# Gating the expert outputs as they leave PSUM and adding them to the rows in DRAM by an accumulating scatter

## The chip, the core and the metric

The kernel runs on one core of one Trainium2 chip, alone. The metric is the device time of one execution in microseconds (us). The kernel is written in float32, with products split into a high and a low part where they need the precision.

## What is computed

One layer of a decoder runs over 544 tokens: 512 prompt rows and 32 sample rows of 1024 channels. A mixer of three gated branches is added to the input and gives `h`. Then a mixture of experts is added to `h`, and a last RMS norm gives the output. The part that matters here is the mixture:

```
grp   = argmax(softmax(xn @ w_group + b_group))            # 4 groups
top2  = top_k(exp_logits inside grp, 2)                    # 8 experts each, 32 in all
gate  = grp_w * softmax(top2 values)                       # two gates for each token
for each expert e, each token t that chose it:
    hb = silu(xn[t] @ w_gate_e[e]) * (xn[t] @ w_up_e[e])   # 1024 -> 512
    y[t] += (hb @ w_down_e[e]) * gate                      # 512 -> 1024
out = final_norm(h + y)
```

## The kernel before, in words

The mixer takes about the first 467 us. It ends with `h` in SBUF as `x`, five chunks of 128 tokens (the last has 32), and SyncE stores each chunk to `h_rows` in DRAM. Then the router's logits, the choice of experts and the tables of the places are made on TensorE and VectorE, each step behind the one before.

The experts follow as a loop written out 32 times, one block of 64 tokens for each expert (`CAP`), with a loop behind it for blocks that overflow. A tile holds 64 tokens as 128 partitions of 512 channels: each token has two half rows. For expert `e`, GpSimd gathers the half rows from `h_rows` by an indirect DMA with the indices in `block_rows`; TensorE turns them (`turn_rows`); VectorE scales them (`take_rows`); TensorE makes gate and up products (`gate_up`); ScalarE and VectorE make the hidden rows (`silu`, `times_up`); TensorE turns these (`turn_hidden`) and makes the down product (`down`); ScalarE copies it out of PSUM into `yo` (`take_output`); GpSimd scatters `yo` by an indirect DMA into `expert_rows`, a DRAM tensor that has a place of its own for each of a token's two experts. Two buffers of `xg`, `yo` and the others alternate.

SyncE loads the weights, 6.29 MB for an expert, into three buffers. The load for expert `e` waits until the products of expert `e - 3` are done, so at most two experts are loaded ahead.

A slot of a block that no token uses has an index beyond `bounds_check` in the gather and in the scatter, and that half row is not moved.

When all scatters have landed, SyncE reads `expert_rows` back, two rows for each token (`y_place`). VectorE multiplies each by its gate and adds it to `x` (`last_sum`), GpSimd does the chunk of 32 rows; ScalarE squares and sums each row and takes the root; VectorE scales (`last_norm`); SyncE stores the outputs.

The index table is made on TensorE: a product of `at_place` (which place of a block an assignment takes) with `in_block`, which has four parts of 48 columns: gather row, scatter row, and the high and low part of the row's norm. VectorE turns the result into `block_rows`, and `routed` lets the other engines go.

Of the kernel before, what the change touches and what calls it, by code (L numbers as in the profile page):

```python
# [13 lines left out]
P = 128  # L14
# [30 lines left out]
def _columns(parts):  # L45
# [9 lines left out]
    ("expert", NE), ("group_of", NE), ("group", NG), ("place", P), ("block", NBLK), ("gather_row", 2 * NCH), ("scatter_row", 2 * NCH),  # L55
    ("valid", NCH), ("half", 1), ("rep", NS), ("steps", MAXB), ("further", NOVF), ("count", NG * 16), ("pad", 1),
# [3 lines left out]
def shape_constants():  # L60
# [36 lines left out]
def program(nc, d, out, ctx):  # L97
# [28 lines left out]
    block_rows = sb("block_rows", [P, 2 * NBLK], I32)  # L126
    idx_now = sb("idx_now", [P, 2], I32)
# [3 lines left out]
    def part(first, n):  # L131
        return area[:, first:first + n]
# [62 lines left out]
    xg = [part(E + s * 512, 512) for s in range(2)]  # L195
# [7 lines left out]

    def y_place(c):
        return part(c * 2 * D, 2 * D)
# [13 lines left out]
    rstd_low = scratch(1, 16)[:, 0, 8:8 + NCH]  # L219
    logits = scratch(NCH, NG + NE)  # L220
# [17 lines left out]
    empty = cand_b[:, 0:2].rearrange("p a b -> p (a b)")  # L238

    at_place = split("at_place", [P, 2 * NCH, P], E)[:]  # L240
    in_block = split("in_block", [P, 2 * NCH, 4 * NBLK], E + 2 * NCH * P)[:]
    compare_e = tiles(E + 2 * NCH * (P + 4 * NBLK), NOVF, NE)
    junk_h = bias_rows[:].rearrange("p h t -> p (h t)")
    assert 4 * T < 1 << 13 and 2 * NCH * (P + 4 * NBLK) + NOVF * NE <= KD * T
# [6 lines left out]
    y_dram = nc.dram_tensor("expert_rows", (T * 2 * 2, W), F32, kind="Internal").ap()  # L251
# [63 lines left out]
    h_stored = sem("h_stored")  # L315
    exp_in = sem("exp_in")
# [20 lines left out]
    idx_in = [sem(f"idx_in{s}") for s in range(2)]  # L337
    y_loaded = [sem(f"y_loaded{c}") for c in range(NCH)]
    summed = sem("summed")
    final_root = sem("final_root")  # L340
    final_done = sem("final_done")
    pool_summed = sem("pool_summed")
# [120 lines left out]
    def _(sp):  # L463
# [120 lines left out]
    def _(pe):  # L584
# [194 lines left out]
        for c in range(2 * NCH):  # L779
            last = pe.matmul(ps[:, 4, 0:4 * NBLK], at_place[:, c], in_block[:, c], start=(c == 0), stop=(c == 2 * NCH - 1))  # L780
# [60 lines left out]
    def _(act):  # L841
# [220 lines left out]
    def _(dve):  # L1062
# [10 lines left out]

        dve.wait_ge(mean_sq, 1)
# [328 lines left out]
        own(v.tensor_tensor(in_block[:, :, 0:NBLK], cand_b, wide(const["gather_row"].unsqueeze(2), [P, 2 * NCH, NBLK]), ALU.mult))  # L1403
        own(v.tensor_tensor(in_block[:, :, NBLK:2 * NBLK], cand_b, wide(const["scatter_row"].unsqueeze(2), [P, 2 * NCH, NBLK]), ALU.mult))
        for n, rstd in ((2, rstd_high[:].bitcast(F32)), (3, rstd_low)):
# [4 lines left out]

        own(v.tensor_tensor(compare_e, wide(further[:, 1:2], [P, NOVF, NE]),
# [5 lines left out]
        dve.wait_ge(product, N_T + 4)  # L1417
        rows = ps[:, 4, 0:2 * NBLK]
        v.tensor_copy(rstd_of[:], ps[:, 4, 2 * NBLK:3 * NBLK])
        own(v.tensor_scalar(empty, rows, 0.0, OFF, ALU.is_equal, ALU.mult))  # L1420
        v.tensor_tensor(rstd_of[:], ps[:, 4, 3 * NBLK:4 * NBLK], rstd_of[:], ALU.add)
        own(v.scalar_tensor_tensor(empty, empty, const["half"], rows, ALU.add, ALU.add))
        v.tensor_scalar(block_rows[:], empty, -2.0, None, ALU.add).then_inc(routed, 1)
# [30 lines left out]
        own(v.memset(stat[:, 95:96], EPS))  # L1454
        dve.wait_ge(norm_rows_loaded, 16)

        def last_sum(c):
            dve.wait_ge(y_loaded[c], 16)
            yr = y_place(c).rearrange("p (k n) -> p k n", k=2)
            own(v.scalar_tensor_tensor(x[:, c], yr[:, 0], gate_of[:, 0, c:c + 1], x[:, c], ALU.mult, ALU.add))  # L1460
            v.scalar_tensor_tensor(x[:, c], yr[:, 1], gate_of[:, 1, c:c + 1], x[:, c], ALU.mult, ALU.add).then_inc(summed, 1)  # L1461

        def last_norm(c):
# [5 lines left out]
        last_sum(0)  # L1469
        last_sum(1)  # L1470
        last_norm(0)
        last_sum(2)
        last_norm(1)
        last_sum(3)
        last_norm(2)
        last_norm(3)
        last_norm(4)

    @block.gpsimd
    def _(pool):  # L1480
# [42 lines left out]
        with pool.Fori(0, NOVF) as j:  # L1523
            with pool.If(n_over > j):
                pool.wait_ge(xg_turned, NE + j)
                pool.wait_ge(scattered[0], NE // 2 * 16 + j * 16)
                pool.sem_inc(waits_met, 1)
                g.tensor_copy(idx_now[:, 0:1], block_rows[:, bass.ds(NE + j, 1)]).then_inc(idx_in[0], 1)
                g.tensor_copy(idx_now[:, 1:2], block_rows[:, bass.ds(NBLK + NE + j, 1)]).then_inc(idx_in[1], 1)
                pool.wait_ge(idx_in[0], j + 1)  # L1530
                pool.sem_inc(waits_met, 1)
                gather(0, idx_now[:, 0:1])
                pool.wait_ge(idx_in[1], j + 1)
                pool.wait_ge(yo_ready, NE + j + 1)
                pool.sem_inc(waits_met, 1)
                scatter(0, idx_now[:, 1:2])

        pool.wait_ge(y_loaded[NCH - 1], 16)
        rows = y_place(NCH - 1)[0:NS].rearrange("p (k n) -> p k n", k=2)
        for k in range(2):  # L1540
            own(g.tensor_scalar(rows[:, k], rows[:, k], gate_of[0:NS, k, NCH - 1:NCH], None, ALU.mult))
            last = g.tensor_tensor(x[0:NS, NCH - 1], x[0:NS, NCH - 1], rows[:, k], ALU.add)
            if k == 0:
                own(last)
        last.then_inc(pool_summed, 1)
# [27 lines left out]
```

## Time and profile before

| | us |
|---|---|
| median of 3 runs (lowest to highest) | 1028.43 (1027.98 to 1028.86) |
| the profiled execution | 1027.61 |
| its span in the profile | 1025.8 |
| TensorE busy | 849.6 |
| VectorE busy | 349.4 |
| ScalarE busy | 199.2 |
| GpSimd busy | 89.3 |

The span is the time from the first to the last instruction of the profiled execution; its own time is a little longer. Busy times overlap, and their shares are averages over stages that have different limits. All transfers share sixteen DMA engines; their busy share is given by slices of the span.

### The profile page before, as it was taken

The numbers are of one execution on the slowest core, as the hardware profiler recorded it, in microseconds if no ns is written. First come the engines' busy times: TensorE is split into PE (matmuls) and PEld (weight loads), VectorE is DVE, ScalarE is ACT, GpSimd is POOL, SyncE is SP. The second block draws the span as 40 slices with busy tenths as digits, with TensorE's granted clock in tenths as the row PEclk, the third lists the DMA queues.
The fourth block names the chain that finished last, engine by engine and source line by source line (L and its number), as shares of the span: only waits on it lengthen the run. The fifth ranks groups of instructions, "written<-read, shape, count | busy, mean of one in ns | idle before, by whom it ended". The sixth has DMA issues, their size and how long they took to land.

```text
span 1025.8 us, 12405 instructions
## 1 busy us (share of the span) xinstructions
PE 849.6 (83%) x5199; PEld 582.1 (57%) x5199; DVE 349.4 (34%) x502; ACT 199.2 (19%) x304; POOL 89.3 (9%) x78
## 2 busy tenths in 40 slices
PE   1999999999999997996388898888878788787740
PEld 0899999999999997994133333323333223232310
DVE  3224856778777648125500000000000000000008
ACT  3421333222222353023011100100000001100003
POOL 2100000000000000000101111101101101011004
PEclk9999999999999998998599999999999989999995
DMA  9322222113133119737079999999999999999934
GB/s 276 107 83 83 83 83 81 42 50 128 62 107 121 42 54 357 292 124 292 17 282 420 420 420 419 419 418 420 419 418 420 421 419 421 420 419 419 412 137 194
DMA packets 73031, 262.18 MB, mean 256 GB/s; under 512 B 8359, under 2 KB 42307, under 8 KB 47840
## 3 DMA queue, kind: packets, MB, share of 16 engines
q1 hardware_dynamic: 67856, 252.46, 62.4%
q0 software_dynamic: 5120, 8.93, 2.4%
q8 instruction: 42, 0.69, 0.3%
q14 instruction: 13, 0.11, 0.0%
HBM read 256.09 MB, written 13.74 MB: 263 GB/s over the span
## 4 chain that ended last, share of the span: by engine, by line
PE 77%; DVE 11%; issue 6%; ACT 4%; DMA 2%; DVEq 0%; POOLq 0%; SPq 0%; ACTq 0%
PE ps L629 25%; PE ps L799 23%; PE ps L820 12%; PE ps L652 8%; PE ps L789 2%; PE ps L810 2%; DVE area L1438 2%; ACT area L1034 1%; DVE area L1113 1%; DVE xrows L1080 1%; ACT w_high L854 1%; DVE w_low L1100 1%; PE ps L600 1%; PE ps L714 1%; DVE xrows L1461 1%
## 5 line engine op out<-in xcount | busy, mean ns | idle before, releaser
L799 PE MATMUL ps<-area 128*64 128x512 f32 x1024 | 236.2, 615 | 29.8 <-issue 29.0
L799 PEld LDWEIGHTS ps<-area 128*64 128x64 f32 x1024 | 82.1, 141 | 181.5 <-issue 180.2
L629 PE MATMUL ps<-x_high,w_high 128*128 128x272 f32 x640 | 174.2, 290 | 0.6 <-DVE y_low L1258 0.6
L629 PE MATMUL ps<-x_low,w_high 128*128 128x272 f32 x640 | 173.3, 290 | 0.0
L1429 DVE TENSOR_TENSOR area<-ps,norm_cols 128x512 f32<-128x512 f32 x32 | 22.1, 692 | 432.3 <-PE ps L789 432.3
L820 PE MATMUL ps<-area 128*64 128x512 f32 x512 | 126.9, 641 | 14.8 <-ACT area L1034 14.8
L629 PE MATMUL ps<-x_high,w_low 128*128 128x272 f32 x640 | 133.1, 289 | 0.0
L629 PEld LDWEIGHTS ps<-x_high,w_high 128*128 128x128 f32 x640 | 121.1, 189 | 1.2 <-DVE w_low L1100 1.0
L629 PEld LDWEIGHTS ps<-x_low,w_high 128*128 128x128 f32 x640 | 121.2, 189 | 0.1
L1100 DVE TENSOR_TENSOR w_low<-area,w_high 128x2048 fp32r<-128x2048 f32 (+1 forms) x36 | 69.7, 1936 | 109.5 <-ACT w_high L854 109.5
L629 PEld LDWEIGHTS ps<-x_high,w_low 128*128 128x128 f32 x640 | 100.6, 189 | 0.0
L820 PEld LDWEIGHTS ps<-area 128*64 128x64 f32 x512 | 36.1, 146 | 83.5 <-issue 62.6
L854 ACT CAST w_high<-area 128x2048 fp32r<-128x2048 f32 (+1 forms) x37 | 60.1, 1625 | 116.0 <-PE ps L629 80.5
L1113 DVE SCALAR_TENSOR_TENSOR area<-area,param 128x512 f32<-128x512 f32 x120 | 81.0, 745 | 0.0
L1500 POOL DMA_INDIRECT area<-h_rows,block_rows x32 | 33.1, 1033 | 473.4 <-issue 471.0
L1505 POOL DMA_INDIRECT expert_rows<-area,block_rows x32 | 32.5, 1015 | 410.5 <-ACT area L1040 399.2
L1028 ACT ACTIVATE area<-ps,rstd_of 128x256 f32<-128x256 f32 x32 | 15.2, 474 | 235.7 <-PE ps L799 235.7
L629 PE MATMUL ps<-y_low,w_high 128*128 128x272 f32 x192 | 51.8, 289 | 0.0
L652 PE MATMUL ps<-w_high,m_high 128*128 128x256 f32 (+1 forms) x160 | 45.9, 287 | 7.1 <-DVE xrows L1177 7.1
L629 PE MATMUL ps<-y_high,w_high 128*128 128x272 f32 x192 | 51.8, 288 | 0.0
L810 PE MATMUL ps<-cst,area 128*128 128x128 f32 x64 | 16.1, 334 | 38.1 <-DVE area L1438 38.1
L652 PE MATMUL ps<-w_low,m_high 128*128 128x256 f32 (+1 forms) x160 | 46.0, 287 | 0.0
(229 smaller groups left out, 860.1 us busy)
## 6 DMA issues: line engine op xcount, KB each, us to landing
area<-in_w_gate_e SPq DMA_DIRECT2D x32, 2048.0 KB, 32.4
area<-in_w_up_e SPq DMA_DIRECT2D x32, 2048.0 KB, 34.1
area<-in_w_down_e SPq DMA_DIRECT2D x32, 2048.0 KB, 34.4
area<-in_w_in SPq DMA_DIRECT2D x22, 1024.0 KB, 5.1
area<-in_w_out SPq DMA_DIRECT2D x4, 1024.0 KB, 10.5
area<-expert_rows SPq DMA_DIRECT2D x4, 1024.0 KB, 9.7
xrows<-in_x_prompt SPq DMA_DIRECT2D x4, 512.0 KB, 4.9
area<-in_w_branch_pool SPq DMA_DIRECT2D x4, 512.0 KB, 3.3
```

The source lines that it names most:

```text
L629: last = pe.matmul(ps[:, 2 * r + half, 0:HT], w[:, k, c * P:(c + 1) * P], src[:, k, half * HT:(half + 1) * HT], start=(k == 0 and len(part ...
L652: last = pe.matmul(ps[0:rows, bank, s * 256:(s + 1) * 256], src[:, k, c * P:c * P + rows], w[:, k], start=(i == 0), stop=(i == len(terms) ...
L789: last = pe.transpose(ps[:, s, c * P:(c + 1) * P], v[:, :, c], ident)
L799: last = pe.matmul(ps[g * CAP:(g + 1) * CAP, 2 + s].rearrange("p (m f) -> p m f", m=2), xgT[s][:, k % 4, (k // 4) * CAP:(k // 4 + 1) * CAP ...
L810: last = pe.transpose(ps[:, 4 + s, c * P:(c + 1) * P], v[:, :, c], ident)
L820: last = pe.matmul(ps[g * CAP:(g + 1) * CAP, 6 + s], hT[s][:, k % 2, (k // 2) * CAP:(k // 2 + 1) * CAP], dn[w][:, k, g * W:(g + 1) * W], s ...
L854: s_.copy(w_high[s][:, 0:kt], wring[s][:, 0:kt]).then_inc(high_ready, 1)
L1100: v.tensor_tensor(w_low[s][:, 0:kt], wring[s][:, 0:kt], w_high[s][:, 0:kt].bitcast(F32), ALU.subtract).then_inc(low_ready, 1)
L1113: last = v.scalar_tensor_tensor(yc[:, q, 0:SEQ], cext[:, q, k:k + SEQ], w, yc[:, q, 0:SEQ], ALU.mult, ALU.add)
L1429: v.tensor_tensor(xgT[s].rearrange("p c (h t) -> p c h t", h=2), ps[:, s].rearrange("p (c h t) -> p c h t", c=4, h=2), wide(norm_cols[:].r ...
L1500: pool.indirect_dma_start(xg[s], None, h_dram.rearrange("t (h n) -> (t h) n", h=2), bass.IndirectOffsetOnAxis(ap=idx, axis=0), bounds_chec ...
L1505: pool.indirect_dma_start(y_dram, bass.IndirectOffsetOnAxis(ap=idx, axis=0), yo[s], None, bounds_check=4 * T - 1, oob_is_err=False).then_i ...
```

## The change

The output tile is multiplied by its gates when ScalarE takes it out of PSUM, and the scatter adds it to the rows of a second copy of `h`, in a DRAM tensor `sum_rows`. For that:

- SyncE stores `x` twice, to `h_rows` and to `sum_rows`.
- The table has a gather row, the norm's two parts, and, in a second product behind the indices, the gates' high and low part (`gate_slot`). One index serves for the gather and the scatter.
- The index of an unused slot points to a spare row behind the tokens, a different one for each partition. The gather's bound still leaves it out; the scatter's bound takes it.
- GpSimd waits before each scatter until the scatter before it has landed.
- At the end SyncE reads the rows of `sum_rows` into `x`, and ScalarE and VectorE norm them. `last_sum` and GpSimd's sums are gone. The square root's table is asked for ahead of the wait.
- The gathered tiles `xg` move to other places of SBUF.

```diff
-        c[:, CONST["gather_row"].start + k * NCH:][:, :NCH] = (2 * token + 2) * (token < T)
-        c[:, CONST["scatter_row"].start + k * NCH:][:, :NCH] = (4 * token + 2 * k + 2) * (token < T)
+        c[:, CONST["row"].start + k * NCH:][:, :NCH] = (2 * token + 2) * (token < T)
+
+    c[:, CONST["unused_row"]] = (2 * T + 2 + p - (p >= CAP))[:, None]
...
-    xg = [part(E + s * 512, 512) for s in range(2)]
+    xg = [bias_rows[:].rearrange("p h t -> p (h t)"), pool_w[:].rearrange("p g n -> p (g n)")]
...
-    y_dram = nc.dram_tensor("expert_rows", (T * 2 * 2, W), F32, kind="Internal").ap()
+    sum_dram = nc.dram_tensor("sum_rows", (T + CAP, D), F32, kind="Internal").ap()
...
             sp.dma_start(h_dram[c * P:c * P + n], x[0:n, c]).then_inc(h_stored, 16)
+            if c == NCH - 1:
+
+                for a in range(NCH):
+                    n = chunk_rows(a)
+                    sp.dma_start(sum_dram[a * P:a * P + n], x[0:n, a]).then_inc(sum_stored, 16)
...
-        y_rows = y_dram.rearrange("(t f) n -> t (f n)", f=4)
-        for c in (4, 0, 1, 2, 3):
+        for c in range(NCH):
             n = chunk_rows(c)
-            sp.dma_start(y_place(c)[0:n], y_rows[c * P:c * P + n]).then_inc(y_loaded[c], 16)
+            sp.dma_start(x[0:n, c], sum_dram[c * P:c * P + n]).then_inc(y_loaded[c], 16)
...
-            last = pe.matmul(ps[:, 4, 0:4 * NBLK], at_place[:, c], in_block[:, c], start=(c == 0), stop=(c == 2 * NCH - 1))
+            last = pe.matmul(ps[:, 4, 0:3 * NBLK], at_place[:, c], in_block[:, c, 0:3 * NBLK], start=(c == 0), stop=(c == 2 * NCH - 1))
+        last.then_inc(product, 1)
+        pe.wait_ge(gates_in, 1)
+        for c in range(2 * NCH):
+            last = pe.matmul(ps[:, 5, 0:2 * NBLK], at_place[:, c], in_block[:, c, 3 * NBLK:], start=(c == 0), stop=(c == 2 * NCH - 1))
         last.then_inc(product, 1)
...
-            s_.copy(yo[s], ps[:, 6 + s]).then_inc(yo_ready, 1)
-
-        act.wait_ge(routed, 1)
+            s_.activation(yo[s], ps[:, 6 + s], ACT.Identity, scale=gate_slot[:, bass.ds(e, 1)]).then_inc(yo_ready, 1)
+
+        act.wait_ge(routed, 2)
...
+        s_.activation(stat[:, 140:141], stat[:, 95:96], ACT.Sqrt)
         for c in range(NCH):
             n = chunk_rows(c)
-            act.wait_ge(*((summed, c + 1) if c < NCH - 1 else (pool_summed, 1)))
+            act.wait_ge(y_loaded[c], 16)
...
         def scatter(s, idx):
-            pool.indirect_dma_start(y_dram, bass.IndirectOffsetOnAxis(ap=idx, axis=0), yo[s], None,
-                                    bounds_check=4 * T - 1, oob_is_err=False).then_inc(scattered[s], 16)
+            pool.indirect_dma_start(sum_dram.rearrange("t (h n) -> (t h) n", h=2), bass.IndirectOffsetOnAxis(ap=idx, axis=0), yo[s], None,
+                                    bounds_check=2 * T + P - 1, oob_is_err=True, compute_op=ALU.add).then_inc(scattered[s], 16)
...
+        pool.wait_ge(sum_stored, 16 * NCH)
         for e in range(NE):
             if e + 2 < NE:
                 pool.wait_ge(xg_turned, e + 1)
                 pool.sem_inc(waits_met, 1)
                 gather(e % 2, block_rows[:, e + 2:e + 3])
+            if e >= 1:
+
+                pool.wait_ge(scattered[(e - 1) % 2], ((e - 1) // 2 + 1) * 16)
             pool.wait_ge(yo_ready, e + 1)
             pool.sem_inc(waits_met, 1)
-            scatter(e % 2, block_rows[:, NBLK + e:NBLK + e + 1])
-
+            scatter(e % 2, block_rows[:, e:e + 1])
```

Where instructions stand, at three places. First GpSimd's program from the mixer's last piece (`w_low`) to the first scatters, before; the gathers are L1500 and the scatters L1505, and brackets name the semaphores that a row waits for:

```order
L1497 TENSOR_TENSOR w_low_52<-area,w_high_50 128x2048 [waits high_ready]
L1500 DMA area<-h_rows,block_rows 128x512 [waits routed,h_stored]
L1500 DMA area<-h_rows,block_rows 128x512
L1500 DMA area<-h_rows,block_rows 128x512 [waits xg_turned]
L1505 DMA expert_rows<-area,block_rows 2176x512 [waits yo_ready]
```

The same place after the change, where the gathers are L1501 and the scatters L1506:

```order
L1498 TENSOR_TENSOR w_low_52<-area,w_high_50 128x2048 [waits high_ready]
L1501 DMA bias_rows<-h_rows,block_rows 128x512 [waits routed,h_stored]
L1501 DMA pool_w<-h_rows,block_rows 128x512
L1501 DMA bias_rows<-h_rows,block_rows 128x512 [waits sum_stored,xg_turned]
L1506 DMA sum_rows<-area,block_rows 1216x512 [waits yo_ready]
L1501 DMA pool_w<-h_rows,block_rows 128x512 [waits xg_turned]
L1506 DMA sum_rows<-area,block_rows 1216x512 [waits scattered0,yo_ready]
```

Each scatter from the second on now waits for the one before it (`scattered0`, `scattered1`) as well as for its own tile, and the first ones wait for the second copy of the rows.

Second, VectorE's program at the tables, before: the last three of four products into `in_block`, the overflow list (L1411 to L1415), then the indices from PSUM:

```order
L1404 TENSOR_TENSOR in_block<-area,cst 128x10x48 [waits dve_step]
L1406 TENSOR_TENSOR in_block<-area,rstd_high 128x10x48 [waits dve_step]
L1406 TENSOR_TENSOR in_block<-area 128x10x48
L1411 TENSOR_TENSOR area<-area,cst 128x512
L1413 TENSOR_REDUCE area<-area 128x16 [waits dve_step]
L1414 TENSOR_SCALAR ovf<-area 128x16 [waits dve_step]
L1415 CAST ovf<-area 128x1 [waits dve_step]
L1419 COPY rstd_of<-ps 128x48 [waits product,dve_step]
L1420 TENSOR_SCALAR area<-ps 128x96
L1421 TENSOR_TENSOR rstd_of<-ps,rstd_of 128x48 [waits dve_step]
L1422 SCALAR_TENSOR_TENSOR area<-area,cst,ps 128x96
L1423 TENSOR_SCALAR block_rows<-area 128x96 [waits dve_step]
```

And after:

```order
L1413 TENSOR_TENSOR in_block<-area,cst 128x10x48 [waits dve_step]
L1415 TENSOR_TENSOR in_block<-area,rstd_high 128x10x48 [waits dve_step]
L1415 TENSOR_TENSOR in_block<-area 128x10x48
L1421 CAST gate_high<-gate_of 128x10
L1422 TENSOR_TENSOR area<-gate_of,gate_high 128x10 [waits dve_step]
L1425 COPY rstd_of<-ps 128x48 [waits product,dve_step]
L1426 TENSOR_SCALAR area<-ps,cst 128x48
L1427 TENSOR_TENSOR rstd_of<-ps,rstd_of 128x48 [waits dve_step]
L1428 SCALAR_TENSOR_TENSOR area<-area,cst,ps 128x48
L1429 TENSOR_SCALAR block_rows<-area 128x48 [waits dve_step]
L1431 TENSOR_TENSOR in_block<-area,gate_high 128x10x48
L1431 TENSOR_TENSOR in_block<-area 128x10x48
```

The scatter's product is gone, the overflow list has moved behind `block_rows` (it is L1433 to L1437 now), and the two gate products (L1431) stand between; the sums into `gate_slot` (L1440, L1441) follow the overflow list.

Third, VectorE's program at the end, before: the first two chunks' sums and the first norm (L1466, L1467):

```order
L1460 SCALAR_TENSOR_TENSOR xrows<-area,gate_of,xrows 128x1024 [waits y_loaded0,norm_rows_loaded,dve_step]
L1461 SCALAR_TENSOR_TENSOR xrows<-area,gate_of,xrows 128x1024 [waits dve_step]
L1460 SCALAR_TENSOR_TENSOR xrows<-area,gate_of,xrows 128x1024 [waits y_loaded1]
L1461 SCALAR_TENSOR_TENSOR xrows<-area,gate_of,xrows 128x1024 [waits dve_step]
L1466 RECIPROCAL stat<-stat 128x1 [waits final_root]
L1467 SCALAR_TENSOR_TENSOR xrows<-xrows,stat,area 128x1024 [waits dve_step]
```

And after, from the end of the overflow loop to the second norm:

```order
L1467 REGISTER_ALU
L1467 COMPARE_AND_BRANCH
L1476 RECIPROCAL stat<-stat 128x1 [waits final_root,norm_rows_loaded]
L1477 SCALAR_TENSOR_TENSOR xrows<-xrows,stat,area 128x1024 [waits dve_step]
L1476 RECIPROCAL stat<-stat 128x1 [waits final_root]
```

Of each chunk only the reciprocal and the last product are left there.

## Rows read from the trace of the kernel before

**Rows 1.** The page's 40 slices: DMA busy tenths.
```profile
DMA  9322222113133119737079999999999999999934
```

**Rows 2.** Busy time by stage: start:end, length, engines, then PEclk, DMA share, GB/s.
```profile
560.00:600.00 40.00, 35.09 (x156) 12.50 (x157) 3.25 (x6) 4.18 (x9) 6.12 (x6) 0.96 1.01 420
900.00:960.00 60.00, 50.06 (x214) 18.64 (x210) 4.33 (x8) 5.14 (x11) 7.04 (x7) 0.94 1.01 419
1000.00:1026.00 26.00, 0.00 (x0) 0.00 (x0) 21.58 (x18) 8.39 (x16) 11.22 (x4) 0.50 0.48 193
```

**Rows 3.** DMA queues and issues between 520 and 960 us.
```profile
q1 hardware_dynamic: 22864, 175.78, 96.2%
q0 software_dynamic: 4640, 8.04, 4.9%
...
expert_rows<-area,block_rows POOLq DMA_INDIRECT x29, 6.8
```

**Rows 4.** The scatters' line L1505, time from start to landing.
```profile
DMA to landing us min/median/max: 2.4/6.8/8.1
```

**Rows 5.** The chain that ended last, from 960 us: start, length, what.
```profile
975.81 1.63 issue
...
990.29 0.59 ACT area L1040
...
991.73 2.38 DMA expert_rows<-area,block_rows
...
994.18 0.35 SPq L574
...
994.58 6.65 DMA area<-expert_rows
...
1001.35 1.30 DVE xrows L1460
```

**Rows 6.** Order of time, from 1019 us: start, length, engine, line, operation.
```profile
1019.04 1.06 ACT L1057 ACTIVATE area<-xrows 128x1024 f32<-128x1024 f32 x1 [2.43 <-DVE xrows L1461]
...
1020.22 0.29 ACT L1058 ACTIVATE stat<-stat 128x1 f32<-128x1 f32 x1
1020.42 1.04 ACT L1057 ACTIVATE area<-xrows 32x1024 f32<-32x1024 f32 x1
1020.55 0.16 DVE L1466 RECIPROCAL stat<-stat 128x1 f32<-128x1 f32 x1
1020.75 1.28 DVE L1467 SCALAR_TENSOR_TENSOR xrows<-xrows,stat,area 128x1024 f32<-128x1024 f32 x1
...
1023.43 0.33 SPq L579 DMA_DIRECT2D out_y_sample<-xrows  x1
```

**Rows 7.** DMA issues of the last 34 us: count, KB each, us to landing.
```profile
area<-expert_rows SPq DMA_DIRECT2D x1, 256.0 KB, 3.3
```

**Rows 8.** The chain around the routing, as in rows 5.
```profile
498.41 0.67 DVE in_block L1404
...
499.10 1.24 DVE in_block L1406 x2
...
500.38 2.46 PE ps L780 x10
...
503.80 0.22 DVE block_rows L1423
...
505.03 2.94 DMA area<-h_rows,block_rows
```

**Rows 9.** VectorE in order of time between 500 and 510 us.
```profile
500.24 0.68 DVE L1411 TENSOR_TENSOR area<-area,cst 128x512 f32<-128x512 f32 x1
500.96 0.69 DVE L1413 TENSOR_REDUCE area<-area 128x16 f32<-128x512 f32 x1
...
509.34 0.69 DVE L1429 TENSOR_TENSOR area<-ps,norm_cols 128x512 f32<-128x512 f32 x1 [5.33 <-PE ps L789]
```

**Rows 10.** DMA busy tenths in 40 slices between 480 and 520 us.
```profile
DMA  9999500000000000000000000003510220000000
```

More of the change, by code:

```diff
@@ L54 @@
     ("ident", P), ("causal", P), ("before", P), ("ones", P), ("blocks", NS),
-    ("expert", NE), ("group_of", NE), ("group", NG), ("place", P), ("block", NBLK), ("gather_row", 2 * NCH), ("scatter_row", 2 * NCH),
-    ("valid", NCH), ("half", 1), ("rep", NS), ("steps", MAXB), ("further", NOVF), ("count", NG * 16), ("pad", 1),
+    ("expert", NE), ("group_of", NE), ("group", NG), ("place", P), ("block", NBLK), ("row", 2 * NCH),
+    ("valid", NCH), ("half", 1), ("unused_row", 1), ("rep", NS), ("steps", MAXB), ("further", NOVF), ("count", NG * 16), ("pad", 1),
 ])
@@ L237, in program @@
     both = scratch(5, 2 * NCH)
-    empty = cand_b[:, 0:2].rearrange("p a b -> p (a b)")
+    empty = scratch(1, NBLK)[:, 0]
     at_place = split("at_place", [P, 2 * NCH, P], E)[:]
-    in_block = split("in_block", [P, 2 * NCH, 4 * NBLK], E + 2 * NCH * P)[:]
-    compare_e = tiles(E + 2 * NCH * (P + 4 * NBLK), NOVF, NE)
+    in_block = split("in_block", [P, 2 * NCH, 5 * NBLK], E + 2 * NCH * P)[:]
+    compare_e = tiles(E + 2 * NCH * (P + 5 * NBLK), NOVF, NE)
     junk_h = bias_rows[:].rearrange("p h t -> p (h t)")
-    assert 4 * T < 1 << 13 and 2 * NCH * (P + 4 * NBLK) + NOVF * NE <= KD * T
+    assert 2 * T + P < 1 << 12 and 2 * NCH * (P + 5 * NBLK) + NOVF * NE <= KD * T
     const = {k: cst[:, v] for k, v in CONST.items()}
@@ L315, in program @@
     h_stored = sem("h_stored")
+    sum_stored = sem("sum_stored")
+    gates_in = sem("gates_in")
     exp_in = sem("exp_in")
@@ L336, in program @@
     yo_ready = sem("yo_ready")
-    idx_in = [sem(f"idx_in{s}") for s in range(2)]
+    idx_in = sem("idx_in")
     y_loaded = [sem(f"y_loaded{c}") for c in range(NCH)]
-    summed = sem("summed")
     final_root = sem("final_root")
     final_done = sem("final_done")
-    pool_summed = sem("pool_summed")
     block = ctx.enter_context(nc.Block())
@@ L1072, in wide @@
             return a.broadcast_to(shape)
+        dve.wait_ge(zeroed, 1)
+        v.memset(stat[:, 95:96], EPS)
         dve.wait_ge(mean_sq, 1)
@@ L1402, in _ @@
         own(v.tensor_tensor(cand_b, c10("block", NBLK), b10(4, NBLK), ALU.is_equal))
-        own(v.tensor_tensor(in_block[:, :, 0:NBLK], cand_b, wide(const["gather_row"].unsqueeze(2), [P, 2 * NCH, NBLK]), ALU.mult))
-        own(v.tensor_tensor(in_block[:, :, NBLK:2 * NBLK], cand_b, wide(const["scatter_row"].unsqueeze(2), [P, 2 * NCH, NBLK]), ALU.mult))
-        for n, rstd in ((2, rstd_high[:].bitcast(F32)), (3, rstd_low)):
+        own(v.tensor_tensor(in_block[:, :, 0:NBLK], cand_b, wide(const["row"].unsqueeze(2), [P, 2 * NCH, NBLK]), ALU.mult))
+        for n, rstd in ((1, rstd_high[:].bitcast(F32)), (2, rstd_low)):
             last = v.tensor_tensor(in_block[:, :, n * NBLK:(n + 1) * NBLK].rearrange("p (k c) b -> p k c b", k=2),
@@ L1409, in _ @@
         last.then_inc(tables_in, 1)
+        gate_row = gate_of[:].rearrange("p k c -> p (k c)")
+        own(v.tensor_copy(gate_high[:], gate_row))
+        own(v.tensor_tensor(gate_low, gate_row, gate_high[:].bitcast(F32), ALU.subtract))
+        dve.wait_ge(product, N_T + 4)
+        rows = ps[:, 4, 0:NBLK]
+        v.tensor_copy(rstd_of[:], ps[:, 4, NBLK:2 * NBLK])
+        own(v.tensor_scalar(empty, rows, 0.0, const["unused_row"], ALU.is_equal, ALU.mult))
+        v.tensor_tensor(rstd_of[:], ps[:, 4, 2 * NBLK:3 * NBLK], rstd_of[:], ALU.add)
+        own(v.scalar_tensor_tensor(empty, empty, const["half"], rows, ALU.add, ALU.add))
+        v.tensor_scalar(block_rows[:], empty, -2.0, None, ALU.add).then_inc(routed, 1)
+        for n, gate in ((3, gate_high[:].bitcast(F32)), (4, gate_low)):
+            last = v.tensor_tensor(in_block[:, :, n * NBLK:(n + 1) * NBLK], cand_b, wide(gate.unsqueeze(2), [P, 2 * NCH, NBLK]), ALU.mult)
+        last.then_inc(gates_in, 1)
         own(v.tensor_tensor(compare_e, wide(further[:, 1:2], [P, NOVF, NE]),
@@ L1415, in _ @@
         own(v.tensor_copy(ovf[:, NOVF:], further[:, 1, NE - 1:NE]))
[L1417 to L1423, printed above, removed]
+        dve.wait_ge(product, N_T + 5)
+        own(v.tensor_copy(gate_slot[:], ps[:, 5, 0:NBLK]))
+        v.tensor_tensor(gate_slot[:], ps[:, 5, NBLK:2 * NBLK], gate_slot[:], ALU.add).then_inc(routed, 1)
         def take_rows(e, s):
@@ L1452, in _ @@
                 times_up(NE + j, 0)
-        own(v.memset(stat[:, 95:96], EPS))
         dve.wait_ge(norm_rows_loaded, 16)
[L1457 to L1463, printed above, removed]
+        for c in range(NCH):
             n = chunk_rows(c)
@@ L1526, in _ @@
                 pool.wait_ge(scattered[0], NE // 2 * 16 + j * 16)
+                pool.wait_ge(scattered[1], NE // 2 * 16)
                 pool.sem_inc(waits_met, 1)
-                g.tensor_copy(idx_now[:, 0:1], block_rows[:, bass.ds(NE + j, 1)]).then_inc(idx_in[0], 1)
-                g.tensor_copy(idx_now[:, 1:2], block_rows[:, bass.ds(NBLK + NE + j, 1)]).then_inc(idx_in[1], 1)
-                pool.wait_ge(idx_in[0], j + 1)
+                g.tensor_copy(idx_now[:], block_rows[:, bass.ds(NE + j, 1)]).then_inc(idx_in, 1)
+                pool.wait_ge(idx_in, j + 1)
                 pool.sem_inc(waits_met, 1)
-                gather(0, idx_now[:, 0:1])
-                pool.wait_ge(idx_in[1], j + 1)
+                gather(0, idx_now[:])
                 pool.wait_ge(yo_ready, NE + j + 1)
                 pool.sem_inc(waits_met, 1)
[L1536 to L1545, printed above, removed]
+                scatter(0, idx_now[:])
 INPUTS = [
```

18 lines of the change are left out of this document (5 added, 13 removed).

## The prediction

> **What bounds the kernel now.** I read the page's DMA slices first. From 520 us to about 975 us the DMA engines are busy nine tenths or more in every slice [rows 1]. The table by stages says the same with a rate: in two stretches taken far apart the DMA share is 1.01 and the rate 419 to 420 GB/s, while TensorE works 35.09 of 40 us and 50.06 of 60 us [rows 2]. So TensorE has room in these 450 us and the DMA engines have none. At the end of the stretch the chain shows it directly: the last expert's gate and up product starts after 1.63 us of "issue" at 975.81, which is a wait for its weights [rows 5]. An expert's three matrices are 6.29 MB, 15.0 us at 419 GB/s. Whatever else the DMA engines do there moves the last weights later by its own length; a wait of TensorE, VectorE or ScalarE there costs nothing as long as it is shorter than its slack.
>
> The transfers beside the weights are on queue q0: between 520 and 960 us, 4.9% of the sixteen engines, 8.04 MB, for 29 gathers and 29 scatters [rows 3]. That is 21.6 us of all engines, 0.37 us and 139 KB for one. A full tile of 128 rows of 2 KB is 262 KB. The 139 KB are the used rows alone (1088 assignments of two halves over 32 blocks), so an unused row moves nothing now.
>
> The second thing that bounds it is the end. Nothing runs beside it: TensorE is at 0.00 in the last 26 us [rows 2]. The chain goes from the last output copy (990.29) to the scatter (2.38 us from 991.73), to SyncE at 994.18, to the first read of expert rows, 6.65 us, to VectorE from 1001.35 on [rows 5], and VectorE sums and norms until the last store is issued at 1023.43 [rows 6].
>
> **The end, after the change.** The read of 4.5 MB, the two multiply-adds for each chunk and GpSimd's part for the short chunk go; five reads of finished rows take their place, 2.2 MB. The first is 512 KB. 256 KB landed in 3.3 us [rows 7] and 256 KB more take 0.6 us at 419 GB/s, so 3.9 us after the 0.4 us from SyncE's wait to the transfer's start. The other chunks land 1.3 us apart. Per chunk, ScalarE takes 1.38 us (1019.04 to 1020.42) and VectorE's reciprocal and product 1.48 us (1020.55 to 1020.75, then 1.28) [rows 6]: VectorE is the slower, and both are slower than the reads. From SyncE's start: 0.4 + 3.9, then ScalarE's first chunk 1.5, five chunks on VectorE 7.3, and from the last product to the end of the span 2.4 (1023.43 to 1025.8), together 15.5 us where there are 31.6 now (994.18 to 1025.8). The end gives back 16.1 us. The square root's table load moves ahead of the first chunk, beside the last scatter. The copy that becomes a scaled one keeps its shape and I leave its 0.59 us [rows 5].
>
> **The start of the experts.** VectorE's chain to the row indices loses the table product of L1404, 0.69 us to the next start, and the table matmul has 144 columns for 192: its 2.46 us lose between nothing and a quarter, 0.6; I take 0.4 [rows 8]. The index arithmetic is over 48 columns for 96, 0.1 us. The DMA engines are idle at that point [rows 10] and the stretch begins with the first expert, so 1.2 us are gained in full, at least 0.7. The gates' tables are built behind the indices: two products like L1404 and ten matmuls over 96 columns, at most 0.67 + 0.67 + 2.46 = 3.8 us after the indices, while the first gathered rows land about 4.0 us after them (504.02 to 507.97) [rows 8]. VectorE's overflow list, two instructions of 0.68 and 0.69 us and two short ones, now stands behind the indices too; with the gates' tables and sums VectorE has some 3.6 us of work in the 5.3 us that it waits today before 509.34 [rows 9]. That is cover for all of it, with little to spare on TensorE: if the gates came late, the first expert would start late by the excess, under a microsecond.
>
> The second copy of the rows, 2.2 MB and five issues on SyncE, stands ahead of three weight loads. It takes 5.3 us of DMA; these loads are done by about 485 us and the engines then idle until the gathers [rows 10], so it hides.
>
> **The scatter.** Two things happen to it. Unused rows now go to spare rows beyond the tokens, so all 128 rows of each tile move: 262 KB for 139. And every row is added to what is there. The trace has no accumulating transfer, so I bound it. As plain rows a full tile takes 0.63 us (262 KB at 419 GB/s) to 0.70 us (0.37 scaled by bytes), 0.66 [rows 2, 3]; that is the lower end, since no row moves for less. An added row must be fetched from DRAM as well as from SBUF before it is written. A gather and a scatter, each with one fetch and one write, share the 0.37 us evenly as far as q0's sum tells, so an addition that costs the engine a second fetch is a gather and a scatter in one: 1.32 us. If fetch, fetch and write were each a pass of their own it would be three, 1.98 us; that is the upper end. I take 1.32, the nearest pair of rows. Some 30 scatters come before the last weights, so the stretch grows by 30 x (1.32 - 0.37) = 28.5 us; by 8.7 at the lower end and 48.3 at the upper.
>
> On the price of an addition, the Trainium skill (Collectives: The Full Stack, "Why ReduceScatter is half of AllGather") says that a DMA that adds issues two reads for each chunk on the same read ring and so runs at about half the rate of a copy, with measured 62.28 against 32.35 GB/s. By that ratio, 1.93, a full tile would be an estimated 1.27 us and the stretch 27 us longer; no run here shows it yet.
>
> The last scatter stands in the open: 1.0 us more of engine time and a fetch from DRAM ahead of its write, between nothing and the 2.94 us that a whole gather takes to land when the engines are idle [rows 8]; I take 1.5 us for both.
>
> GpSimd now waits, ahead of each scatter, until the one before has landed. Behind that wait stand the scatter and the gather for the expert after next. A scatter lands within 8.1 us [rows 4], 11 with a fetch on top, against 15 us for an expert: hidden.
>
> **Sum.** The profiled execution took 1027.6 us, span 1025.8 and 1.8 around it; the median of the runs is 0.8 higher, 1028.4. On the median: -1.2 (start) + 28.5 (scatters in the stretch) - 16.1 (end) + 1.5 (last scatter) = +12.7, so 1041 us.
>
> **Rivals.**
> - *An addition costs the engines no more than a copy* (the fetch from DRAM goes beside the next packet's write). For it: an engine's fetches and writes can overlap, and the trace shows only their sum. Against: weights and indirect rows move at the same rate per engine whichever way they go, as if one path carried all (q1 175.78 MB in 96.2%, q0 8.04 MB in 4.9% with its small packets) [rows 3]. Then -1.2 + 8.7 - 16.1 + 0.3 = -8.3, 1020 us: faster. This is the case on the other side; it decides below about 0.9 us a tile, 1.4 times the plain price, where 30 x 0.53 us eat the 16 us of the end.
> - *An addition costs three passes or more*: -1.2 + 48.3 - 16.1 + 2.5 = +33.5, 1062 us. For it: nothing in the trace excludes it. Against: a write of a gathered row costs no pass of its own today.
> - *The scatters become a chain.* If an added tile took 20 us to land, GpSimd would hold every expert for 5 us beyond the 15, and 31 of them would add 155 us, about 1180. It decides from 15 us on; the longest landing today is 8.1.
>
> **Chances.** Two fetches 0.50 (1041, by itself 1031 to 1050, as the price of a tile lies between 1.0 and 1.6 us); a price near the copy's 0.29 (1020, reaching up to 1030); three passes 0.17; a chain 0.04. A measurement of this kernel tells about 0.2%, 2 us, from no change. The copy-price case reaches into the 4 us around no change with 0.03 and is faster by more with 0.26; all the others are slower, 0.71. For the range I leave out the chain and the outer part of the two side cases: 1019 to 1062.
>
> **What would show it.** Right: the rate of the weight queue between 530 and 980 us falls under 419 GB/s with the DMA share still at 1; q0's share goes from 4.9% to about 10%; the last gate and up product starts some 27 us later; SyncE's first read of sums to the end of the span takes 15 to 16 us. Wrong: q0's share about 6 to 7% (a copy's price), or 13% and more (three passes); "POOLq" waits between scatters as long as an expert (a chain); a first expert that starts later than before.

## The result and the profile after

The changed kernel takes 1038.38 us, the median of 4 runs (1037.27 to 1039.40), against 1028.24 for the kernel before beside it: 1.0098 times, 95% interval 1.0080 to 1.0115. It is slower by 10.1 us where 12.7 were forecast, and it lies within the range. The profiled execution has a span of 1036.8 us where it had 1025.8: 11.0 us more.

I split these 11.0 us at the same four places in both traces: the first weight load that waits for an expert (SyncE's load of expert 3), the start of the last expert's gate and up product, ScalarE's last output, and SyncE's first read of rows at the end. The first and the last are in the timelines below, the others on the chain. The cuts are at the same places in both, but the last of them need not lie on the path: in the changed kernel it does not, as the chain at the end shows.

| stage | before | after | forecast change | measured change |
|---|---|---|---|---|
| to the first load in the stretch | 519.27 | 519.64 | -1.2 | +0.4 |
| from there to the last gate and up product | 458.2 | 481.4 | +28.5 | +23.2 |
| that product to ScalarE's last output | 12.8 | 12.8 | 0 | 0 |
| last output to SyncE's first read | 3.9 | 6.5 | +1.5 | +2.6 |
| that read to the end of the span | 31.6 | 16.4 | -16.1 | -15.2 |

The DMA queues of the changed kernel between 520 and 960 us, to be read beside [rows 3] (queue, packets, MB, share of sixteen engines; then the scatters' median time to landing):

```profile
q1 hardware_dynamic: 21653, 166.43, 90.6%
q0 software_dynamic: 6150, 11.00, 11.2%
...
sum_rows<-area,block_rows POOLq DMA_INDIRECT x28, 9.3
```

The weight queue moved 166.4 MB where it moved 175.8, in the same 440 us, and q0's share is 11.2% where it was 4.9%: 49.3 us of all engines instead of 21.6. 28 gathers at the 0.37 us of before are 10.4 of these, so one addition of a full tile takes 38.9 / 28 = 1.39 us of engine time. The forecast had 1.32. Engine time is the time that the packets took, summed over the sixteen engines and divided by sixteen.

The same two queues in the stretch itself, from the first load to the last product, before (458.2 us) and after (481.4 us):

```profile
q1 hardware_dynamic: 23733, 182.44, 95.9%
q0 software_dynamic: 4720, 8.17, 4.8%
```

```profile
q1 hardware_dynamic: 23692, 182.15, 90.6%
q0 software_dynamic: 6640, 11.89, 11.0%
```

The scatters' line of the changed kernel (duration of GpSimd's instruction in ns, idle time of GpSimd until ScalarE's output, time to landing), to be read beside [rows 4]:

```profile
L1506 POOL DMA_INDIRECT sum_rows<-area,block_rows x32: 1552/1587/1622, 529.7 to 1015.4; - x32
...
  ACT area L1047: 405.6, 31
...
DMA to landing us min/median/max: 5.0/9.3/10.5
```

GpSimd waited for ScalarE, 405.6 us in 31 waits, and no wait for a scatter is listed. The longest landing is 10.5 us, under the 15 of an expert. So the wait for the scatter before costs nothing in the stretch.

The chain at the end of the changed kernel, as in [rows 5], and the same time in order, as in [rows 6]:

```profile
998.51 2.49 issue
...
1013.84 0.49 ACT area L1047
...
1024.41 1.28 ACT L1061
...
1025.91 1.05 ACT area L1065 x2
```

```profile
1015.36 1.55 POOL L1506 DMA_INDIRECT sum_rows<-area,block_rows  x1 [13.68 <-ACT area L1047]
1020.38 2.34 SPq L577 DMA_DIRECT2D xrows<-sum_rows  x5
1024.41 1.28 ACT L1061 ACT_TABLE_LOAD   x1 [9.89 <-issue]
...
1034.44 0.33 SPq L582 DMA_DIRECT2D out_y_sample<-xrows  x1
```

TensorE still waits for weights (2.49 us of issue ahead of the last product at 1001.00). The last scatter starts at 1015.36 and SyncE reads at 1020.38. A surprise is on ScalarE: its table load, which the change meant to place beside the scatter, stands at 1024.41, after 9.89 us in which ScalarE did no work. In program order the loop for overflowing blocks, 16 turns with a branch each, stands ahead of it. Between the last output and the table load the chain runs through this loop on ScalarE and not through the scatter and the read, so here the loop ends last.

The start, on the chain of the changed kernel, to be read beside [rows 8]:

```profile
499.85 2.42 PE ps L783 x10
...
503.20 0.19 DVE block_rows L1429
...
504.57 2.38 PE ps L787 x10
...
509.50 10.12 PE ps L806 x32
```

The table product of 144 columns takes 2.42 us, that of 96 columns 2.38, and that of 192 columns took 2.46: ten of them cost nearly the same at these three widths. The indices come at 503.39 instead of 504.02. The gain does not arrive: the first gate and up product begins 0.6 us earlier, at 509.50 instead of 510.09, and takes 10.12 us. In the kernel before, on the same chain, it took 9.17:

```profile
510.09 9.17 PE ps L799 x32
```

The reason is the granted clock (PEclk, the third column from the end of the stage table: 0.50 is 1.2 GHz, 1.00 is 2.4 GHz). Before:

```profile
513.00:514.00 1.00, 1.00 (x4) 0.24 (x2) 0.00 (x0) 0.00 (x0) 0.00 (x0) 0.50 0.00 0
514.00:515.00 1.00, 1.00 (x6) 0.28 (x4) 0.00 (x0) 0.00 (x0) 0.00 (x0) 0.87 0.00 0
515.00:516.00 1.00, 1.00 (x6) 0.28 (x4) 0.00 (x0) 0.00 (x0) 0.00 (x0) 1.00 0.00 0
```

and after the change:

```profile
514.00:515.00 1.00, 1.00 (x6) 0.30 (x4) 0.00 (x0) 0.00 (x0) 0.00 (x0) 0.50 0.00 0
515.00:516.00 1.00, 1.00 (x6) 0.18 (x4) 0.00 (x0) 0.00 (x0) 0.00 (x0) 0.71 0.00 0
516.00:517.00 1.00, 1.00 (x8) 0.41 (x6) 0.00 (x0) 0.00 (x0) 0.00 (x0) 1.00 0.00 0
```

The clock rises between 514 and 515 us in the one and between 515 and 516 us in the other, so the product runs at the lower level for some 4 us before and some 6 us after. Why it rises later when the product starts earlier is not shown. SyncE's first load of the stretch, which waits for this product, follows it; before and after:

```profile
519.27 0.37 SPq L501 DMA_DIRECT2D area<-in_w_gate_e  x1
```

```profile
519.64 0.37 SPq L500 DMA_DIRECT2D area<-in_w_gate_e  x1
```

### The profile page after: what moved, and what is told of

It reads as the page before. It is cut to its first block, busy times and chain, and to the rows that moved or that the text cites. A ratio compares the mean times of both kernels' runs of the same rounds, so it can differ in the third digit from the quotient of the medians.

```text
span 1036.8 us, 12423 instructions
## 1 busy us (share of the span) xinstructions
PE 855.0 (82%) x5209; PEld 586.1 (57%) x5209; DVE 335.7 (32%) x499; ACT 202.1 (19%) x305; POOL 96.8 (9%) x74
## 4 chain that ended last, share of the span: by engine, by line
PE 76%; DVE 10%; issue 9%; ACT 4%; DMA 0%; ACTq 0%; DVEq 0%
PE ps L632 25%; PE ps L806 23%; PE ps L827 13%; PE ps L655 8%; PE ps L796 2%; PE ps L817 2%; DVE area L1456 1%; ACT area L1041 1%; DVE area L1123 1%; DVE w_low L1110 1%; DVE xrows L1090 1%; ACT w_high L861 1%; PE ps L603 1%; PE ps L717 1%; DVE xrows L1477 1%
## 5 line engine op out<-in xcount | busy, mean ns | idle before, releaser
L827 PE MATMUL ps<-area 128*64 128x512 f32 x512 | 130.1, 655 | 14.8 <-ACT area L1041 14.8
L1506 POOL DMA_INDIRECT sum_rows<-area,block_rows x32 | 50.8, 1586 | 416.4 <-ACT area L1047 405.6
L1035 ACT ACTIVATE area<-ps,rstd_of 128x256 f32<-128x256 f32 x32 | 15.2, 474 | 252.5 <-PE ps L806 252.4
L1501 POOL DMA_INDIRECT bias_rows<-h_rows,block_rows x16 | 16.9, 1059 | 467.7 <-issue 467.7
L1047 ACT ACTIVATE area<-ps,gate_slot 128x512 f32<-128x512 f32 x32 | 22.0, 687 | 133.3 <-PE ps L827 133.3
L817 PE MATMUL ps<-cst,area 128*128 128x128 f32 x64 | 16.1, 334 | 38.1 <-DVE area L1456 38.1
## 6 DMA issues: line engine op xcount, KB each, us to landing
area<-in_w_in SPq DMA_DIRECT2D x22, 1024.0 KB, 5.1
area<-in_w_out SPq DMA_DIRECT2D x4, 1024.0 KB, 10.5
```

The costliest lines, as they stand in the source:

```text
L817: last = pe.transpose(ps[:, 4 + s, c * P:(c + 1) * P], v[:, :, c], ident)
L827: last = pe.matmul(ps[g * CAP:(g + 1) * CAP, 6 + s], hT[s][:, k % 2, (k // 2) * CAP:(k // 2 + 1) * CAP], dn[w][:, k, g * W:(g + 1) * W], s ...
L1047: s_.activation(yo[s], ps[:, 6 + s], ACT.Identity, scale=gate_slot[:, bass.ds(e, 1)]).then_inc(yo_ready, 1)
L1506: pool.indirect_dma_start(sum_dram.rearrange("t (h n) -> (t h) n", h=2), bass.IndirectOffsetOnAxis(ap=idx, axis=0), yo[s], None, bounds_ch ...
```

## Experiments

The first four came from one chip and share their runs of the kernel before, 1028.66 us (1028.24 beside the changed kernel). The first three and the changed kernel make a square: write or add, all rows or used rows.

**Write instead of add, all rows.**

```diff
-                                    bounds_check=2 * T + P - 1, oob_is_err=True, compute_op=ALU.add).then_inc(scattered[s], 16)
+                                    bounds_check=2 * T + P - 1, oob_is_err=True).then_inc(scattered[s], 16)
```

> The changed kernel with a scatter that writes instead of adding; all 128 rows of a tile still move. Its sums are left out, so its output is not the layer's. Theory A (an addition costs the DMA engines a second fetch for each row): a tile falls from the 1.4 us of engine time that the profile shows to about 0.66, the stretch of the weights shrinks by 10 to 15 us and the last scatter by 2, so 1021 to 1027 us. Rival B (the unused rows are the whole cost, an addition is as cheap as a copy): 1036 to 1038. Rival C (the wait for the scatter before is the cost): 1036 to 1038.

It took 1020.44 us, 0.9922 (0.9907 to 0.9937), just under what was expected. Its queues between 520 and 960 us:

```profile
q1 hardware_dynamic: 22508, 173.01, 94.4%
q0 software_dynamic: 4640, 11.63, 6.7%
```

6.7% of 440 us are 29.5 us; less 29 gathers at 0.37 that leaves 0.65 us for a full tile that is written. Adding it takes 1.39 us, 2.1 times as long. Rival B falls: without the addition 18 us go, though the same rows move. Rival C does not fall by this run alone, since a written tile also lands sooner (7.0 us in the median for 9.3); it falls with GpSimd's waits above, none of which is for a scatter.

**Add, used rows only.**

```diff
-                                    bounds_check=2 * T + P - 1, oob_is_err=True, compute_op=ALU.add).then_inc(scattered[s], 16)
+                                    bounds_check=2 * T - 1, oob_is_err=False, compute_op=ALU.add).then_inc(scattered[s], 16)
```

> The changed kernel with a scatter whose bound leaves out the unused slots, so it adds the used rows alone, 53% of them. Theory A: q0's engine time for a scatter falls to about 0.75 us, the stretch grows by 5 to 12 us over the kernel before where it grew by 23, and the whole takes 1020 to 1027 us, less than before. Rival B: a scatter costs 0.37 us as before the change, the stretch does not grow, 1012 to 1016. If leaving rows out saves nothing in an addition: 1037 to 1039.

It took 1024.80 us, 0.9964 (0.9951 to 0.9977): faster than the kernel before.

```profile
q1 hardware_dynamic: 22579, 173.58, 94.1%
q0 software_dynamic: 6305, 7.86, 7.4%
```

7.4% are 32.6 us, and a tile with its used rows takes 0.75 us, 54% of the full one. Rows that the bound leaves out cost an addition next to nothing on the engines: in the trace's list of packets such a row is one of 8 bytes that took 9 ns in the median, an added row one of 176 ns. On the clock the saving is smaller: from the first load to the last product it is 12.9 us less than with all rows added (468.5 for 481.4), where 30 tiles with 0.64 us less of engine time would make 19.

**Write, used rows only.** Both edits together.

> Both edits: writes the used rows alone. The sums are left out. Theories A and B alike: the stretch is as long as in the kernel before, only the shorter end is left, 1011 to 1015 us. Rival C (the wait ahead of each scatter holds the experts): over 1020.

It took 1014.35 us, 0.9860 (0.9845 to 0.9875).

```profile
q1 hardware_dynamic: 22873, 175.85, 96.1%
q0 software_dynamic: 4640, 8.04, 4.8%
```

The queues are those of the kernel before again, and from the first load to the last product it is 457.1 us where the kernel before had 458.2. Most of what is left, 14.3 us of the median, is the end: from ScalarE's last output to the end of the span it is 23.0 us here and 35.5 in the kernel before. The end of this run shows the loop once more:

```profile
993.95 2.47 SPq L577 DMA_DIRECT2D xrows<-sum_rows  x5
1000.56 1.28 ACT L1061 ACT_TABLE_LOAD   x1 [9.89 <-issue]
```

SyncE reads at 993.95, and ScalarE begins its table load only at 1000.56, 6.6 us later. As in the changed kernel, the loop ends last. In all four corners of the square the time from ScalarE's last output to the end of the span is 22.9 to 23.0 us, so the corners differ by the stretch and, by up to 1.5 us, by the first load.

The square, in us of the median, and in brackets the time from the first load to the last product:

| | used rows | all rows |
|---|---|---|
| write | 1014.35 (457.1) | 1020.44 (463.7) |
| add | 1024.80 (468.5) | 1038.38 (481.4) |

The corner of the changed kernel was taken beside other runs of the kernel before, which were 0.4 us faster.

**ScalarE's loop skipped.**

```diff
-        with act.Fori(0, NOVF) as j:
-            with act.If(n_over > j):
-                silu(NE + j, 0)
...
+        with act.If(n_over > 0):
+            with act.Fori(0, NOVF) as j:
+                with act.If(n_over > j):
+                    silu(NE + j, 0)
...
```

> The changed kernel with ScalarE's overflow loop of 16 turns inside one branch that is skipped when nothing overflows. The profile of the changed kernel shows ScalarE in that loop from 1014.4 to 1024.2 us and then loading its table, while the first sums land at about 1024. Theory: the table load moves ahead of the wait and the end gets 1.2 to 1.6 us shorter, 1036.8 to 1037.2 us. Rival (the read of the sums ends last): no change, within 0.3 us.

It took 1036.78 us, 1.0081 (1.0067 to 1.0095); the changed kernel has 1.0098 (1.0080 to 1.0115), so the times alone do not part them. The trace does:

```profile
1014.48 1.28 ACT L1062 ACT_TABLE_LOAD   x1 [0.52 <-issue]
...
1019.68 2.27 SPq L577 DMA_DIRECT2D xrows<-sum_rows  x5
1023.26 1.06 ACT L1066 ACTIVATE area<-xrows 128x1024 f32<-128x1024 f32 x1 [7.28 <-DMA xrows<-sum_rows]
...
1026.99 1.06 ACT L1066 ACTIVATE area<-xrows 128x1024 f32<-128x1024 f32 x1 [0.88 <-DMA xrows<-sum_rows]
```

The table load now stands at 1014.48, beside the scatter. ScalarE starts on the first chunk at 1023.26, released by the read, 3.6 us after SyncE's start, and from that start to the end of the span (1035.2) it is 15.5 us, 0.9 less than in the changed kernel and less of a gain than the 1.2 to 1.6 expected. It is the forecast's figure to the tenth, but by luck: the first chunk was there 0.7 us sooner than forecast (3.6 us for 0.4 + 3.9), and then ScalarE waited 0.88 us for the third chunk, a wait that the forecast did not have. The rest of the difference between the two traces is an earlier first load, 518.81 instead of 519.64.

**Half rows added.** To see whether an addition is paid by bytes or by rows:

```diff
-            pool.indirect_dma_start(sum_dram.rearrange("t (h n) -> (t h) n", h=2), ..., yo[s], None,
+            pool.indirect_dma_start(sum_dram.rearrange("t (h n) -> (t h) n", h=4), ..., yo[s][:, 0:W // 2], None,
```

> The changed kernel with an addition of the first 256 columns of each half row only, on 128 rows of 1 KB; the sums are incomplete and lie at other places. Theory A (an addition costs by bytes, a second fetch of the row): a tile takes about 0.7 us of engine time, the whole about 1020 to 1024. Rival D (an addition costs by row, whatever its length, as by a round trip to DRAM in each engine): 1.4 us a tile as with whole rows, 1036 to 1038.

It took 1020.32 us, 0.9923 (0.9908 to 0.9937), beside runs of the kernel before at 1028.31.

```profile
q1 hardware_dynamic: 22495, 172.92, 94.1%
q0 software_dynamic: 6456, 7.83, 7.8%
```

7.8% are 34.3 us, and a tile of 128 rows of 1 KB takes 0.81 us, 58% of the 1.39 for 2 KB. The price goes mostly by bytes, with a small part by row; rival D falls.

The traces also keep the time of each packet, which the views only sum. An added row is a packet of its own: 176 ns for 2 KB (median of 4096 in the changed kernel), 101 ns for 1 KB (median of 4096 here). A plain packet of q0 takes 159 ns for two rows together, 4 KB, and 85 ns for one. So 1 KB more costs 75 ns when it is added and 37 ns when it is copied, twice as much by the byte, and some 26 ns of an added row do not go by bytes. Over the whole execution the packets give 1.46 us for a full tile added, 0.83 with the used rows, 0.85 with half rows and 0.66 written, up to a tenth more than the windows above, at whose edges tiles are cut.

On the clock the half rows cost less than their engine time: from the first load to the last product it is 463.5 us, as with full rows written (463.7), while the used rows, with as many bytes on q0 (7.86 MB for 7.83), took 468.5. No run shows why.

**Used rows added, loop skipped.** The bound that leaves out unused rows and the skipped loop in one kernel, on the chip and with the runs of the half-row one.

> The addition of the used rows alone together with the skipped overflow loop of ScalarE. Where the addition was shorter ScalarE came out of its loop later than the first sums landed (1010.55 against about 1009 us in that run), so the loop and the table load behind it cost 2 to 3 us there. Theory: 1021.5 to 1023.3 us. Rival (the loop hides behind the read): 1024.8, no change.

It took 1023.00 us, 0.9958 (0.9946 to 0.9970), near the upper end of what was expected. From SyncE's read (1006.07) to the end of the span (1020.9) it is 14.8 us; without the skip it was 17.6 (1005.30 to 1022.9).

**The same, with TensorE kept busy through the routing.**

```diff
+        def keep_warm(n):
+            for _ in range(n):
+                pe.matmul(ps[:, 6], const["ones"], cst[:, 0:512], start=True, stop=True)
+
+        keep_warm(9)
         pe.wait_ge(chosen, 1)
...
+        keep_warm(14)
         pe.wait_ge(tables_in, 1)
...
+        keep_warm(2)
         pe.wait_ge(gates_in, 1)
```

> The same, with 25 matmuls on constants (128 by 512, float32, into an unused bank) in TensorE's idle stretches between the router's logits and the gates' product. In the runs so far the granted clock is 0.50 from 480 us to between 513 and 516 us, and the first expert's gate and up product takes 9 to 10 us where later ones take 7.1. Theory: the clock is at 1.00 when the first expert starts, its product takes 7.1 us, the table products are shorter too, and the whole is 2 to 4 us under the run without these matmuls, 1018 to 1021. Rival: the clock stays at 0.50 or the extra matmuls delay the tables, 1022 to 1026.

It took 1019.92 us, 0.9921 (0.9908 to 0.9934), 3.1 us under the run without these matmuls. The gates' tables and the first turned rows in order of time, and the first expert's product on the chain:

```profile
503.86 1.32 PE L794 MATMUL ps<-in_block,at_place 128*128 128x96 f32 x10 [0.56 <-DVE in_block L1439]
506.75 0.72 PE L803 MATMUL ps<-cst,bias_rows 128*128 128x128 f32 x4 [1.58 <-DMA bias_rows<-h_rows,block_rows]
```

```profile
508.35 8.81 PE ps L813 x32
```

The product for the gates' tables takes 1.32 us instead of 2.38 (the one for the indices runs into a matmul on constants, so its own time cannot be read off), and the first expert's product begins 1.2 us earlier than in the changed kernel. But it takes 8.81 us, not 7.1, so one number of the expectation fails. The stage table says why:

```profile
506.00:508.00 2.00, 0.72 (x4) 0.56 (x4) 0.40 (x2) 0.00 (x0) 0.27 (x1) 1.00 0.37 107
508.00:510.00 2.00, 1.65 (x6) 0.54 (x8) 0.30 (x1) 0.00 (x0) 1.00 (x1) 0.65 0.00 0
510.00:512.00 2.00, 2.00 (x8) 0.63 (x6) 0.00 (x0) 0.00 (x0) 0.00 (x0) 0.50 0.26 72
512.00:514.00 2.00, 2.00 (x12) 0.61 (x10) 0.00 (x0) 0.00 (x0) 0.00 (x0) 1.00 0.00 0
```

After the gates' product TensorE waited 1.58 us for the gathered rows, and the clock fell to 0.50 once more.

**Two more such matmuls behind the gates' product.** This run and the next are from a third chip, beside runs of the kernel before at 1028.51.

> The best version so far with two more matmuls on constants behind the gates' product, since in that run the granted clock fell back to 0.50 from 508.7 to 512 us, after TensorE had been idle from 505.2 to 506.8, and the first gate and up product took 8.8 us. Theory: the clock stays at 1.00, the product takes 7.1 us, 1.0 to 1.8 us under that run, 1018 to 1019 us. Rival: the clock falls back all the same, or the extra matmuls hold up the first turned rows, 1019.5 to 1021 us.

The first product and the clock under it:

```profile
507.60 7.09 PE L814 MATMUL ps<-area 128*64 128x512 f32 x32 [0.88 <-DVE area L1456]
```

```profile
508.00:510.00 2.00, 2.00 (x12) 0.72 (x10) 0.00 (x0) 0.00 (x0) 0.55 (x1) 1.00 0.25 66
510.00:512.00 2.00, 2.00 (x12) 0.64 (x10) 0.00 (x0) 0.00 (x0) 0.00 (x0) 1.00 0.02 6
```

The clock stays at 1.00 and the product takes 7.09 us; the first load of the stretch comes at 514.72, against 517.18 without the two. The median is 1019.46 us, 0.9913 (0.9898 to 0.9929), and overlaps with the run without them: the effect on the stage is shown, that on the whole is not.

**The kernel before with the same matmuls**, to see what it could have had without the change (9, 14 and 2 of them):

> The kernel before the change with the same extra matmuls on constants in TensorE's idle stretches (9, 14 and 2). It tells how much of the last version's gain the old kernel could have had. Theory: the clock is up when the first expert starts, 2 to 4 us faster, 1024.5 to 1026.5 us, so that the accumulating version with the used rows alone still is 4 to 6 us ahead. Rival: the old kernel's table stretch is differently paced and the matmuls gain nothing, 1028 us.

It took 1024.40 us, 0.9963 (0.9951 to 0.9976). In its trace the first load of the stretch comes at 517.04 instead of 519.27, and from there to the last product it is 458.1 us as before; so 2.2 us of the gain are seen at the start and the rest of the 4.1 is not placed. Some 3 to 4 us of the best version's gain thus come with the extra matmuls, which either kernel can have. The run with the used rows, the skipped loop and the same matmuls (9, 14 and 2), 0.9921 beside its own runs of the kernel before, is some 4 us ahead of this one's 0.9963; these belong to the gating on exit with additions of the used rows alone and the skipped loop.

## Why the prediction was right

The mechanism held. The total came nearer than its terms: the stretch was forecast 5.3 us too long, and the start, the last scatter and the end came out 1.6, 1.1 and 0.9 us worse, so the errors cancel but for 1.7 us.

- **What bounds the stretch.** Right. The DMA engines were full before and after, and what the scatters took came out as a later last product. In the square the stretch grows with the scatters' engine time: 457.1, 463.7, 468.5 and 481.4 us at 0.37, 0.65, 0.75 and 1.39 a tile. The half rows (463.5 at 0.81) do not fit this order.
- **The price of an addition.** The forecast took two fetches, 1.32 us a full tile, between 0.66 and 1.98. Measured: 0.65 written and 1.39 added, 1.46 by all packets. The Trainium skill's rule (Collectives: The Full Stack, "Why ReduceScatter is half of AllGather"), half the rate because two sources are read, gave 1.27; the trace is 9% above it by the window and 15% by all packets. That the second fetch is the mechanism is not seen in a trace; the runs show that an addition is paid for mostly by bytes, at twice the price of a copy.
- **The growth of the stretch** was the term that was sized too high: 28.5 us forecast, 23.2 measured. The price per tile was not the reason: 30 tiles at 1.39 - 0.37 would have been 31 us, and in the stretch q0's packets do take 30.9 us more (11.0% of 481.4 for 4.8% of 458.2). But the weights' packets take 3.3 us less for nearly the same bytes (90.6% and 95.9%; the median packet of 8 KB took 309 ns for 313), and the shares of all queues sum to 101.8% instead of 100.9%, so packets of one engine overlap by 4.3 us more. 30.9 - 3.3 - 4.3 is the growth that was measured. The sum took engine time for time on the clock one to one, and that step failed by a quarter here. The factor is not the same in all runs: over the kernel before, the stretch grew by 10.3 us for 11.4 of engine time with the used rows added, by 5.5 for 8.4 with all rows written, and by 5.3 for 13.2 with half rows added. Why is open.
- **The unused rows.** Right that they count. In the square they cost 6.1 us when written and 13.6 when added.
- **The end.** Right in what went and what came; with the loop skipped it takes the 15.5 us of the forecast, with two errors of 0.7 us that cancel: the first read was quicker, and the reads were not all hidden behind VectorE. Wrong in one cover: the table load was said to hide beside the last scatter, and ScalarE's overflow loop stood ahead of it. That cost 0.9 us here, and more the sooner the reads start (2.8 with the used rows). The loop was hidden in the kernel before because ScalarE had nothing to do until VectorE's first sums.
- **The last scatter.** Sized too low: 1.5 us forecast, 2.6 measured. From its start to its landing it takes 5.0 us for 2.4, GpSimd's own instruction, 1.55 for 0.98, included; the scaled copy ahead of it, which the forecast left at 0.59 us, takes 0.69. In the changed kernel this was not on the path: the first chunk was there at about 1024.0 (3.6 us after SyncE's start, as in the run that skips the loop), and ScalarE came out of its loop and table load only at 1025.7.
- **The start.** The step that failed outright: -1.2 us forecast, +0.4 measured. The narrower table product gained 0.04 us, and the 0.6 us of earlier start went into a product that ran longer at the lower clock. The first load lies between 518.6 and 520.1 us in the runs without extra matmuls, so a term of this size is not told apart from what the start varies by. The cover for the gates' tables held: TensorE turned the first rows 0.6 us earlier than before. So did that for the second copy of the rows: the weight loads behind it were done by about 492 us instead of 485, still ahead of the gathers.
- **The rivals.** The copy price was excluded by the runs that write, three passes by 1.39 us a tile where they needed 1.98, the chain by GpSimd's waits.

## What to carry to other kernels

Where the DMA engines bound a stretch, price every edit in their time, and expect somewhat less of it on the clock: an addition on the way to DRAM cost about two copies of its bytes here, and padding rows that were skipped for next to nothing are then paid twice. A scatter whose bound leaves unused rows out keeps that saving under addition too, and this alone turned a loss of 1.0% into a gain of 0.4%. When a stage at the end becomes shorter, read on each engine what stands in program order between its last work and its next, for a loop that does nothing was hidden as long as the engine waited anyway.

## What the runs showed of the hardware

- An indirect scatter with addition holds GpSimd for 1.59 us (median of 32), a plain one for 1.02.
- Ten matmuls of 192, 144 or 96 columns into the tables took 2.46, 2.42 and 2.38 us at a granted clock of 0.50; at 1.00 those of 96 took 1.32.
- Gathers, which were not touched, landed in 9.3 us (median) instead of 7.4 once the additions shared the engines.
- In one run the granted clock fell back to 0.50 after TensorE had waited 1.58 us for gathered rows, and it stayed at 1.00 in the run with two more matmuls ahead of that wait.
- An added row of 2 KB was a DMA packet of 176 ns, one of 1 KB a packet of 101 ns; two rows copied together took 159 ns, and a row left out by the bound 9 ns (medians).
